# The second half of the modulation, added up among the branches in pieces of 256 columns instead of during the output gate

## The chip, the core and the metric

The kernel runs on one core of one Trainium2 chip. Its time is the device time of one execution in microseconds (us); lower is better. The engines named below are PE (TensorE, the matrix products), DVE (VectorE), ACT (ScalarE), POOL (GpSimd) and SP (SyncE, which here only issues transfers, in the order of its program). Each engine runs its own instructions in the order in which they are written, and waits on counters (semaphores) that the other engines and the transfers raise.

## What is computed

Two blocks in a row on a sequence of 1024 tokens of width 1024. What matters here is in the first block:

```python
mx = silu(c) @ w_ada + b_ada                        # 6 * 1024 numbers
sh1, sc1, ga1, sh2, sc2, ga2 = split(mx, 6)
px = modulate(rmsnorm(x, g_norm1), sh1, sc1) @ w_in
h_mx = bidir_mlstm(...)                             # a scan over chunks, both directions
# branch_merge:
y_f = fft2(px[:, :512]).real @ w_fourier            # Fourier branch
y_m = (sigmoid(px[o columns]) * h_mx) @ w_mlstm     # scan branch, with its output gate
gates = sigmoid(px[last 2048 columns])
merged = gates[:, :1024] * y_f + gates[:, 1024:] * y_m
x = x + ga1 * (merged @ w_out)
hx2 = modulate(rmsnorm(x, g_norm2), sh2, sc2)       # sh2, sc2 are first used here
x = x + ga2 * expert_choice(hx2, ...)               # ga2 is first used here
```

"The second half of the modulation" is sh2, sc2 and ga2: the last 3 * 1024 columns of `silu(c) @ w_ada + b_ada`, 12 MB of `w_ada`. Nothing needs them before the second norm.

## The kernel before

All is float32. A matrix product that needs full accuracy at speed is done in three passes on halves of the numbers: a weight is rounded on ACT (the "hi" half), and DVE takes the difference (the "lo" half), 128 x 2048 numbers at a time (`split_pair`: ACT L1232, DVE L1725). PE then adds hi·hi, hi·lo and lo·hi (`product3`, L693 to L695): 24 products of 512 columns for one bank of results. The results lie in 8 banks, taken in turn; a bank is taken again only when its last reader is done.

The stages around the change, in their order on PE:

- **Output gate** of the scan: for each of 2 halves and 8 tiles of tokens, 24 products of 256 columns (L709 to L711) give one bank; ACT takes the sigmoid (L1244) and DVE multiplies it into the scan's rows `H` (L1738).
- In the same loop of DVE, after each of the first 12 of these 16 products, stands one half step of the modulation: `ada_half` (L1630) takes 4 blocks of 128 rows of `w_ada`, 512 columns wide, multiplies each by its column of `silu_c` and adds it up in `ada_acc` (L1636, L1638). SP brings the 12 pieces of 1 MB in a ring of three (L489).
- PE turns `H` (L719), and then sums `ada_acc` over the partitions by products with ones: two of 512 columns for ga2 (L726) and 16 of one column for sh2 and sc2 (L730). DVE adds the bias (L1746 to L1750).
- **u**: 8 times `product3`, which ACT evacuates (L1258); then the Fourier transform along both axes (L752 to L778), which ends in `FT`.
- **Branches**, 16 steps `n` in 4 groups of 4. In a step PE does `product3` for the f gate and for the m gate ("bg", 24 products each), and then 8 plain float32 products of 512 columns (L796, "by"), 4 for each branch. ACT takes the two sigmoids (L1282). DVE multiplies and adds (L1780, L1782, L1783). Each group has new weights for its gates: SP loads the f part when PE is done with the f gate of the group's last step (L516), and the m part when it is done with the m gate (L518); ACT and DVE split them. On DVE the split of f for the next group stands ahead of step 3, 7 or 11 (`n % 4 == 3`), and the split of m at the head of step 4, 8 or 12 (`n % 4 == 0`). PE waits for them just before the first f and the first m gate of the new group.
- Then the product with `w_out`, the second norm, the routing and the experts.

Of the kernel before, what the change touches and what calls it, by code (L numbers as in the profile page):

```python
# [10 lines left out]
ALU = mybir.AluOpType  # L11
# [3 lines left out]
P = 128  # L15
D = 1024
# [66 lines left out]
KIND_OF |= {name: "modulation" for name in "columns ada_rows mod1 ada_half ga1 ga2 mod2".split()}  # L83
# [8 lines left out]
class Signals:  # L92
# [22 lines left out]
    def landed(self, name, *event):  # L115
        return self.up(name, *event, by=16)
# [30 lines left out]
def place(nc):  # L147
# [82 lines left out]
    t.acc = sb("ada_acc", [P, 3 * D])  # L230
    t.ada_block = sb("ada_block", [P, 2048])
# [11 lines left out]
    t.wr = sb("w_router", [P, KD, 32])  # L243
# [62 lines left out]
def build(nc, A, C, out, scratch):  # L306
# [28 lines left out]
    ada_ring = [as_rows4(t.FT[:, 2 * n:2 * n + 2, :].rearrange("p h n -> p (h n)")) for n in range(2)] + [as_rows4(t.ada_block[:, :])]  # L335
# [74 lines left out]
    def sync_program(sp):  # L410
# [74 lines left out]
        for n in range(12):  # L485
            if n > 2:
                sp.wait_ge(*at("ada_half", 4 + n - 3))
            part, k0 = (4 + n) // 2, 4 * (n % 2)
            sp.dma_start(ada_ring[n % 3], w_ada[:, k0:k0 + 4, halves(4 + part)]).then_inc(*landed(f"ada_ring{n % 3}", 4 + n))  # L489
            if n == 8:  # L490
                sp.wait_ge(*at("o_filled", 0, TT - 1))
                sp.dma_start(cols256(t.half[4]), w_in[:, :, 0:256]).then_inc(*landed("half4", "u"))
# [3 lines left out]
        sp.wait_ge(*at("mod2_filled"))  # L496
        sp.wait_ge(*at("ada_half", 15))
# [10 lines left out]
        for group in range(4):  # L508
            if group < 2:
                for m, name in enumerate(("w_fourier", "w_mlstm")):  # L510
                    sp.dma_start(Y[group][:, m, :, :], by_k(A[name])[:, :, 256 * group:256 * group + 256]).then_inc(*landed(f"half{4 + group}", "y", group, m))
        for group in range(4):
            n = 4 * group + 3
            if group < 3:
                sp.wait_ge(*at("bg_filled", n, 0))
                sp.dma_start(cols256(t.half[2]), w_in[:, :, OFF_BR + 256 * (group + 1):OFF_BR + 256 * (group + 2)]).then_inc(*landed("half2", "f", group + 1))  # L516
                sp.wait_ge(*at("bg_filled", n, 1))
                sp.dma_start(cols256(t.half[0]), w_in[:, :, OFF_BR + D + 256 * (group + 1):OFF_BR + D + 256 * (group + 2)]).then_inc(*landed("half0", "m", group + 1))  # L518
            else:
                for s in range(2):  # L520
                    sp.wait_ge(*at("bg_filled", n, s))
                    sp.dma_start(as_cols(t.wslot[1 - s]), w_out[:, :, halves(s)]).then_inc(*landed(f"wslot{1 - s}", "out"))
            if group < 2:
                sp.wait_ge(*at("by_filled", n, 1))
                for m, name in enumerate(("w_fourier", "w_mlstm")):
                    sp.dma_start(Y[group][:, m, :, :], by_k(A[name])[:, :, 256 * (group + 2):256 * (group + 3)]).then_inc(*landed(f"half{4 + group}", "y", group + 2, m))
# [38 lines left out]
    def tensor_program(pe):  # L565
# [156 lines left out]
        pe.wait_ge(*at("ada_half", 15))  # L722
        for n in range(2):
            b, free = take(("ga2", n), ("ga2", n))
            pe.wait_ge(*free)
            pe.matmul(psum[b][:, :], t.ones[:, :], t.acc[:, 2 * D + n * 512:2 * D + (n + 1) * 512], start=True, stop=True).then_inc(*up("ga2_filled", n))  # L726
        b, free = take(("mod2",), ("mod2", "cols"))
        pe.wait_ge(*free)
        for j in range(16):
            mm = pe.matmul(psum[b][:, j:j + 1], t.acc[:, blocks(j)], t.ones[:, 0:1], start=True, stop=True)  # L730
        mm.then_inc(*up("mod2_filled"))

# [49 lines left out]
        for n in range(16):  # L782
            group, jj, half = n // 4, n // 2 % 2, n % 2
            for m, (name, hi, lo) in enumerate((("f", 3, 2), ("m", 1, 0))):
# [4 lines left out]
                product3(psum[b][:, :], cols256(t.half_r[hi]), cols256(t.half_r[lo]), jj * P, halves(half)).then_inc(*up("bg_filled", n, m))  # L789
            if n % 4 == 0:  # L790
                pe.wait_ge(*at(f"half{4 + group % 2}", "y", group, 1))
# [336 lines left out]
    def scalar_program(ac):  # L1128
# [125 lines left out]
        ac.wait_ge(*at("mod2_filled"))  # L1254
# [304 lines left out]
    def vector_program(ve):  # L1559
# [174 lines left out]
        for i in range(2 * TT):  # L1734
# [4 lines left out]
            if i < 12:  # L1739
                ada_half(4 + i, ada_ring, i % 3, t.acc, 2)  # L1740
# [3 lines left out]
        for n in range(2):  # L1744
            ve.wait_ge(*at("ga2_filled", n))
            ve.tensor_tensor(t.ga2b[:, halves(n)], filled("ga2", n)[:, :], t.ga2b[:, halves(n)], ALU.add).then_inc(*up("ga2", n))  # L1746
        ve.wait_ge(*at("mod2_filled"))
        ve.tensor_tensor(t.mod2[:, 1, :], filled("mod2")[:, 0:8], t.col1[:, 40:48], ALU.add)
        settle(ve.tensor_tensor(t.mod2[:, 0, :], filled("mod2")[:, 8:16], t.col1[:, 48:56], ALU.add), "mod2", "cols")
        ve.scalar_tensor_tensor(t.mod2[:, 0, :], t.mod2[:, 0, :], 1.0, t.col1[:, 8:16], ALU.add, ALU.mult).then_inc(*up("mod2", "scale"))  # L1750
# [19 lines left out]

        for n in range(16):
# [11 lines left out]
            ve.tensor_tensor(MG(n // 2, halves(n % 2)), a, b, ALU.add).then_inc(*up("merged", n))  # L1783

# [491 lines left out]
```

## Time and profile before

| | |
|---|---|
| median of 3 runs | 2143.95 us (2143.63 to 2146.61) |
| the profiled execution | 2143.2 us |
| its span, first to last instruction | 2141.9 us |
| PE busy | 1962.6 us, 92% |
| DVE busy | 1243.3 us, 58% |
| mean granted clock of PE | 0.954 |
| output gate on PE | 390 to 444 us |
| turning of `H` and sums of `ada_acc` on PE | 446 to 464 us |
| u and Fourier on PE | 464 to 569 us |
| branches on PE | 570 to 857 us |

A row of the timeline begins with the start and the duration of a run of like instructions on one engine, then engine, line, operation, what it writes <- what it reads, the shape and the count; in brackets stands the idle time ahead of it and what ended it. Durations of products on PE reach to the modelled end of the last, and so overlap a little with the next row. A float32 product counts as two in the trace, one for each pass. The clock column of a window is the mean granted clock, where 1.00 is the upper level and 0.50 the lower.

### The profile page before, as it was taken

To read this page: it belongs to the slowest core of one execution; us is meant where nothing else is said; L and a number is where in the kernel's file an instruction comes from. 1 tells how busy PE (TensorE), PEld (TensorE's weight loads), DVE (VectorE), ACT (ScalarE), POOL (GpSimd) and SP (SyncE) were. 2 spreads that over 40 slices of the span, in tenths; PEclk is the share of its full clock that TensorE was granted. 3 is DMA by queue.
4 is the path that set the end of the run, shared out by engine and by line. 5 is a ranking of instruction groups with operands and counts; after the bars stand their busy time and mean duration, and the time that the engine had idled before them with its cause. 6 is when DMAs were issued, how large, how long until landed. Compare 5 with 4: busy or idle time off the path is not lost.

```text
span 2141.9 us, 21409 instructions
## 1 busy us (share of the span) xinstructions
PE 1962.6 (92%) x8674; PEld 1470.8 (69%) x8674; DVE 1243.3 (58%) x1432; ACT 840.9 (39%) x1092; POOL 210.5 (10%) x113
## 2 busy tenths in 40 slices
PE   6999978788999999895699999999986999999998
PEld 1444548776566666773488888888865888876786
DVE  1249868941111111547688989898974275894335
ACT  3221135321010110253487878888764322324310
POOL 0100015100000000001211211111210000300003
PEclk9999999889899999996799999999996999999999
DMA  7312030621110112235699999999975111111221
GB/s 278 124 43 79 0 101 1 209 89 59 40 40 20 59 40 75 84 150 202 225 366 389 391 401 378 404 390 400 387 261 180 40 40 40 40 40 40 102 95 79
DMA packets 104212, 341.68 MB, mean 160 GB/s; under 512 B 9201, under 2 KB 42965, under 8 KB 79538
## 3 DMA queue, kind: packets, MB, share of 16 engines
q1 hardware_dynamic: 93266, 313.48, 38.4%
q0 software_dynamic: 4608, 16.78, 3.1%
q10 hardware_dynamic: 6240, 10.05, 1.3%
q8 instruction: 69, 1.13, 0.2%
q14 instruction: 29, 0.24, 0.0%
HBM read 314.84 MB, written 25.21 MB: 159 GB/s over the span
## 4 chain that ended last, share of the span: by engine, by line
PE 69%; DVE 10%; ACT 3%; DMA 2%; issue 2%; ACTq 0%; DVEq 0%
PE bank L916 7%; PE bank L918 7%; PE bank L917 7%; PE bank L796 5%; PE bank L959 4%; PE bank L960 4%; PE bank L961 4%; PE bank L693 3%; PE bank L694 3%; PE bank L695 3%; DVE expert_w_lo L1860 2%; PE bank L1100 2%; PE bank L1102 2%; PE bank L1101 2%; PE bank L838 1%
## 5 line engine op out<-in xcount | busy, mean ns | idle before, releaser
L1860 DVE TENSOR_TENSOR expert_w_lo<-wslot,expert_w_hi 128x2048 fp32r<-128x2048 f32 x188 | 422.1, 2283 | 18.5 <-ACT expert_w_hi L1354 18.2
L1354 ACT CAST expert_w_hi<-wslot 128x2048 fp32r<-128x2048 f32 x192 | 358.5, 1913 | 42.9 <-DMA wslot<-in_experts 42.5
L916 PE MATMUL bank<-expert_w_hi,expert_xT_hi 128*128 128x512 f32 x512 | 202.0, 394 | 5.4 <-DVE expert_xT_lo L1864 5.4
L918 PE MATMUL bank<-expert_w_hi,expert_xT_lo 128*128 128x512 f32 x512 | 200.4, 392 | 0.0
L917 PE MATMUL bank<-expert_w_lo,expert_xT_hi 128*128 128x512 f32 x512 | 200.2, 391 | 0.0
L959 PE MATMUL bank<-XFT_hi,block_w_hi 128*128 128x512 f32 x416 | 170.9, 411 | 5.1 <-DVE block_w_lo L1901 3.7
L960 PE MATMUL bank<-XFT_lo,block_w_hi 128*128 128x512 f32 x416 | 166.2, 400 | 0.0
L961 PE MATMUL bank<-XFT_hi,block_w_lo 128*128 128x512 f32 x416 | 166.1, 399 | 0.0
L693 PE MATMUL bank<-XT_hi,slot_part 128*128 128x512 f32 x320 | 132.9, 415 | 1.5 <-DVE FT L1769 1.5
L694 PE MATMUL bank<-XT_lo,slot_part 128*128 128x512 f32 x320 | 126.5, 395 | 0.0
L695 PE MATMUL bank<-XT_hi,slot_part 128*128 128x512 f32 x320 | 126.5, 395 | 0.0
L637 PE MATMUL bank<-XT,wslot 128*128 128x512 f32 (+1 forms) x320 | 124.1, 550 | 0.0
L916 PEld LDWEIGHTS bank<-expert_w_hi,expert_xT_hi 128*128 128x128 f32 x512 | 96.8, 189 | 25.4 <-DVE expert_xT_lo L1864 5.8
L918 PEld LDWEIGHTS bank<-expert_w_hi,expert_xT_lo 128*128 128x128 f32 x512 | 96.7, 189 | 20.6
L917 PEld LDWEIGHTS bank<-expert_w_lo,expert_xT_hi 128*128 128x128 f32 x512 | 96.8, 189 | 19.7
L1780 DVE TENSOR_TENSOR gate_f<-bank,gate_f 128x512 f32<-128x512 f32 x16 | 11.0, 690 | 166.4 <-PE bank L796 166.4
L637 PEld LDWEIGHTS bank<-XT,wslot 128*128 128x128 f32 x320 | 60.7, 190 | 62.4 <-issue 60.7
L916 PE MATMUL bank<-expert_w_hi,expert_hidT_hi 128*128 128x512 f32 x256 | 102.6, 401 | 0.0
L918 PE MATMUL bank<-expert_w_hi,expert_hidT_lo 128*128 128x512 f32 x256 | 100.0, 391 | 0.0
L917 PE MATMUL bank<-expert_w_lo,expert_hidT_hi 128*128 128x512 f32 x256 | 99.7, 389 | 0.0
L959 PEld LDWEIGHTS bank<-XFT_hi,block_w_hi 128*128 128x128 f32 x416 | 79.2, 190 | 28.1 <-DVE block_w_lo L1901 4.2
L2174 POOL DMA_INDIRECT x_rows<-expert_y,token_of_slot x16 | 67.3, 4205 | 273.3 <-DVE expert_y L1896 273.3
(413 smaller groups left out, 3684.1 us busy)
## 6 DMA issues: line engine op xcount, KB each, us to landing
wslot<-in_experts SPq DMA_DIRECT2D x192, 1024.0 KB, 10.2
wslot<-in_w_in SPq DMA_DIRECT2D x26, 1024.0 KB, 5.2
wslot<-in_w_ada SPq DMA_DIRECT2D x4, 2048.0 KB, 14.1
FT<-in_w_ada SPq DMA_DIRECT2D x8, 1024.0 KB, 6.6
wslot<-in_w_in SPq DMA_DIRECT2D x3, 2048.0 KB, 13.5
x_rows<-in_x SPq DMA_DIRECT2D x8, 512.0 KB, 12.6
H<-in_w_ada SPq DMA_DIRECT2D x4, 1024.0 KB, 5.4
wslot<-ld_rows SPq DMA_DIRECT2D x2, 2048.0 KB, 9.2
```

What stands on the lines that cost most here:

```text
L637: mm = pe.matmul(psum[b][:, 0:n], w[:, k, blocks(h)], t.XT[:, k, c:c + n], start=k == 0, stop=k == KD - 1)
L693: pe.matmul(bank, hi[:, k, c0:c0 + P], t.XH[:, k, cols], start=k == 0, stop=False)
L694: pe.matmul(bank, hi[:, k, c0:c0 + P], XL(k, cols), start=False, stop=False)
L695: mm = pe.matmul(bank, lo[:, k, c0:c0 + P], t.XH[:, k, cols], start=False, stop=k == KD - 1)
L916: pe.matmul(bank[:, :], x_hi[:, kk, :], t.e_hi[r][:, k, :], start=kk == 0, stop=False)
L917: pe.matmul(bank[:, :], x_hi[:, kk, :], t.e_lo[r][:, k, :], start=False, stop=False)
L918: mm = pe.matmul(bank[:, :], x_lo[:, kk, :], t.e_hi[r][:, k, :], start=False, stop=kk == KD - 1)
L959: pe.matmul(psum[b][:, :], wh[:, k, c], t.XFH[:, k, hs], start=k == 0, stop=False)
L960: pe.matmul(psum[b][:, :], wh[:, k, c], t.XFL[:, k, hs], start=False, stop=False)
L961: mm = pe.matmul(psum[b][:, :], wl[:, k, c], t.XFH[:, k, hs], start=False, stop=k == KD - 1)
L1354: ac.copy(t.e_hi[r][:, :, :], e_raw[r]).then_inc(*up("e_hi", n))
L1860: ve.tensor_tensor(t.e_lo[r][:, :, :], e_raw[r], t.e_hi[r][:, :, :].bitcast(F32), ALU.subtract).then_inc(*up("e_lo", n))
```

## The change

`ada_half` is no longer called in the output gate, and the sums and the bias that followed the turning of `H` are gone from there. In their place the 3 * 1024 columns are cut in 12 pieces of 256 columns. In step `n` of the branches, for `n` from 0 to 11, DVE does `ada_part(n)` last: 8 instructions of 128 x 256, one for each block of rows of `w_ada`, each of which waits for the one before. In step `n + 1` PE sums this piece over the partitions between the m gate and the by products (two products of one column for the first 8 pieces, one of 256 columns for the last 4), and DVE adds the bias after `merged`. `ada_acc` is now two buffers of 256 columns. SP loads a piece (1 MB) into columns of `XT` that are free then, when the piece before has been added up.

```diff
@@ sync_program, from the scan to the branches
-        for n in range(12):
-            if n > 2:
-                sp.wait_ge(*at("ada_half", 4 + n - 3))
-            part, k0 = (4 + n) // 2, 4 * (n % 2)
-            sp.dma_start(ada_ring[n % 3], w_ada[:, k0:k0 + 4, halves(4 + part)]).then_inc(*landed(f"ada_ring{n % 3}", 4 + n))
-            if n == 8:
-                sp.wait_ge(*at("o_filled", 0, TT - 1))
-                sp.dma_start(cols256(t.half[4]), w_in[:, :, 0:256]).then_inc(*landed("half4", "u"))
+        sp.wait_ge(*at("o_filled", 0, TT - 1))
+        sp.dma_start(cols256(t.half[4]), w_in[:, :, 0:256]).then_inc(*landed("half4", "u"))
         sp.wait_ge(*at("o_filled", 1, TT - 1))
         sp.dma_start(cols256(t.half[5]), w_in[:, :, 256:512]).then_inc(*landed("half5", "u"))
 
-        sp.wait_ge(*at("mod2_filled"))
-        sp.wait_ge(*at("ada_half", 15))
         sp.dma_start(t.cs[:, :], C["dft_channels"]).then_inc(*landed("dft", 0))
...
+        def ada_parts(first, last):
+            for n in range(first, last):
+                if n:
+                    sp.wait_ge(*at("ada_part", n - 1))
+                sp.dma_start(ada_gap, w_ada[:, :, 3 * D + 256 * n:3 * D + 256 * n + 256]).then_inc(*landed("ada_gap", n))
+
         for group in range(4):
             n = 4 * group + 3
+            ada_parts(4 * group, min(4 * group + 4, 12))
             if group < 3:
                 sp.wait_ge(*at("bg_filled", n, 0))
@@ tensor_program, ahead of u
-        pe.wait_ge(*at("ada_half", 15))
-        for n in range(2):
-            b, free = take(("ga2", n), ("ga2", n))
-            pe.wait_ge(*free)
-            pe.matmul(psum[b][:, :], t.ones[:, :], t.acc[:, 2 * D + n * 512:2 * D + (n + 1) * 512], start=True, stop=True).then_inc(*up("ga2_filled", n))
-        b, free = take(("mod2",), ("mod2", "cols"))
-        pe.wait_ge(*free)
-        for j in range(16):
-            mm = pe.matmul(psum[b][:, j:j + 1], t.acc[:, blocks(j)], t.ones[:, 0:1], start=True, stop=True)
-        mm.then_inc(*up("mod2_filled"))
@@ tensor_program, in a step of the branches, between bg and by
+            if 0 < n <= 12:
+
+                q = n - 1
+                b, free = take(("mod2", q), ("mod2", q))
+                pe.wait_ge(*free)
+                pe.wait_ge(*at("ada_part", q))
+                if q < 8:
+                    for j in range(2):
+                        mm = pe.matmul(psum[b][:, j:j + 1], t.acc[:, q % 2, blocks(j)], t.ones[:, 0:1], start=True, stop=True)
+                else:
+                    mm = pe.matmul(psum[b][:, 0:256], t.ones[:, :], t.acc[:, q % 2, :], start=True, stop=True)
+                mm.then_inc(*up("mod2_filled", q))
@@ scalar_program, ahead of the evacuation of u
-        ac.wait_ge(*at("mod2_filled"))
@@ vector_program, output gate
-            if i < 12:
-                ada_half(4 + i, ada_ring, i % 3, t.acc, 2)
         split_pair(4, 0, "u", 0)
         split_pair(5, 1, "u", 1)
         split_pair(2, 3, "f", 0)
-        for n in range(2):
-            ve.wait_ge(*at("ga2_filled", n))
...
@@ vector_program, ahead of the branches
+        def ada_part(n):
+
+            ve.wait_ge(*at("ada_gap", n))
+            o = t.acc[:, n % 2, :]
+            for k in range(KD):
+                c = t.silu_c[:, k:k + 1]
+                if k == 0:
+                    ins = ve.tensor_scalar(o, ada_gap[:, k, :], c, None, ALU.mult)
+                else:
+                    ins = ve.scalar_tensor_tensor(o, ada_gap[:, k, :], c, o, ALU.mult, ALU.add)
+                if k < KD - 1:
+                    settle(ins, "ada_sum", 4 + n, k)
+            settle(ins, "ada_part", n)
+
+        def modulation_part(q):
+            ve.wait_ge(*at("mod2_filled", q))
+            bank = filled("mod2", q)
+            if q < 8:
+                v, c = 1 - q // 4, 2 * (q % 4)
+                ins = ve.tensor_tensor(t.mod2[:, v, c:c + 2], bank[:, 0:2], t.col1[:, 40 + 2 * q:42 + 2 * q], ALU.add)
+            else:
+                cols = t.ga2b[:, 256 * (q - 8):256 * (q - 8) + 256]
+                ins = ve.tensor_tensor(cols, bank[:, 0:256], cols, ALU.add)
+            settle(ins, "mod2", q)
...
@@ vector_program, at the end of a step of the branches
             ve.tensor_tensor(MG(n // 2, halves(n % 2)), a, b, ALU.add).then_inc(*up("merged", n))
+            if 0 < n <= 12:
+                modulation_part(n - 1)
+            if n < 12:
+                ada_part(n)
```

On PE between the output gate and u, before; the last products of the gate, the turning of `H`, and the sums of `ada_acc` stand ahead of u's first product:

```order
L709 MATMUL bank<-slot_part_73,XT_hi 128x256
L710 MATMUL bank<-slot_part_77,XT_hi 128x256
L711 MATMUL bank<-slot_part_73,XT_lo 128x256
L719 MATMUL bank<-ident,H 128x128 x32
L726 MATMUL bank<-ada_acc,ones 128x512 x2
L730 MATMUL bank<-ones,ada_acc 128x1 x16
L693 MATMUL bank<-XT_hi,slot_part_72 128x512
L694 MATMUL bank<-XT_lo,slot_part_72 128x512
```

The same place on PE now:

```order
L708 MATMUL bank<-slot_part_77,XT_hi 128x256
L709 MATMUL bank<-slot_part_73,XT_lo 128x256
L717 MATMUL bank<-ident,H 128x128 x32
L691 MATMUL bank<-XT_hi,slot_part_72 128x512
L692 MATMUL bank<-XT_lo,slot_part_72 128x512
L693 MATMUL bank<-XT_hi,slot_part_76 128x512
```

The two rows on `ada_acc` are gone, and u's product follows the turning.

On DVE from the end of step 2 of the branches to the head of step 4, before; `slot_part_74<-wslot_70` is the split of f for the second group and `slot_part_72<-wslot_69` that of m:

```order
L1783 TENSOR_TENSOR H<-gate_f_129,memory 128x512
L1725 TENSOR_TENSOR slot_part_74<-wslot_70,slot_part_75 128x2048
L1780 TENSOR_TENSOR gate_f_130<-bank,gate_f_130 128x512
L1782 TENSOR_TENSOR memory<-bank,memory 128x512
L1783 TENSOR_TENSOR H<-gate_f_130,memory 128x512
L1725 TENSOR_TENSOR slot_part_72<-wslot_69,slot_part_73 128x2048
L1780 TENSOR_TENSOR gate_f_129<-bank,gate_f_129 128x512
```

The same place on DVE now:

```order
L1799 TENSOR_TENSOR H<-gate_f_127,memory 128x512
L1779 TENSOR_TENSOR mod_64<-bank,col_55 128x2
L1767 TENSOR_SCALAR ada_acc<-XT,silu_c 128x256
L1769 SCALAR_TENSOR_TENSOR ada_acc<-XT,silu_c,ada_acc 128x256 x7
L1723 TENSOR_TENSOR slot_part_74<-wslot_70,slot_part_75 128x2048
L1796 TENSOR_TENSOR gate_f_128<-bank,gate_f_128 128x512
L1798 TENSOR_TENSOR memory<-bank,memory 128x512
L1799 TENSOR_TENSOR H<-gate_f_128,memory 128x512
L1779 TENSOR_TENSOR mod_64<-bank,col_55 128x2
L1767 TENSOR_SCALAR ada_acc<-XT,silu_c 128x256
L1769 SCALAR_TENSOR_TENSOR ada_acc<-XT,silu_c,ada_acc 128x256 x7
L1723 TENSOR_TENSOR slot_part_72<-wslot_69,slot_part_73 128x2048
```

Nine instructions of the modulation now stand on DVE between the last addition of a step and what follows it; at the end of steps 3, 7 and 11 that is the split of m.

On SP from the start of the branches, before; each row is a transfer of 1 MB (`in_w_in`, the gates' weights) or of 0.5 MB:

```order
L511 DMA wslot_71<-in_w_mlstm 128x4x256
L516 DMA wslot_70<-in_w_in 128x8x256
L518 DMA wslot_69<-in_w_in 128x8x256
L526 DMA wslot_71<-in_w_fourier 128x4x256
L526 DMA wslot_71<-in_w_mlstm 128x4x256
L516 DMA wslot_70<-in_w_in 128x8x256
```

The same place on SP now:

```order
L502 DMA wslot_71<-in_w_mlstm 128x4x256
L507 DMA XT<-in_w_ada 128x8x256 x4
L514 DMA wslot_70<-in_w_in 128x8x256
L516 DMA wslot_69<-in_w_in 128x8x256
L524 DMA wslot_71<-in_w_fourier 128x4x256
L524 DMA wslot_71<-in_w_mlstm 128x4x256
L507 DMA XT<-in_w_ada 128x8x256 x4
```

Four pieces of `w_ada` now stand ahead of the load of f of the next group, in each of the first three groups.

## Rows read from the trace of the kernel before

**Rows 1.** The page, part 4: shares of the chain that ended last

```profile
PE 69%; DVE 10%; ACT 3%; DMA 2%; issue 2%; ACTq 0%; DVEq 0%
```

**Rows 2.** Windows (length, busy time by engine, granted clock, DMA share, GB/s): sums, u, branches

```profile
457.50:464.20 6.70, 6.70 (x34) 6.70 (x32) 0.69 (x1) 0.00 (x0) 0.00 (x0) 0.50 0.00 0
464.20:472.50 8.30, 8.30 (x27) 6.60 (x27) 0.42 (x4) 0.01 (x1) 0.00 (x0) 0.68 0.05 16
580.00:800.00 220.00, 220.00 (x793) 148.99 (x792) 38.12 (x42) 25.99 (x31) 0.00 (x0) 1.00 0.12 39
```

**Rows 3.** Timeline of PE, from the output gate to u

```profile
445.90 3.71 PE L719 MATMUL bank<-ident,H 128*128 128x128 f32 x32 [1.55 <-DVE H L1738]
453.90 3.75 PE L726 MATMUL bank<-ada_acc,ones 128*128 128x512 f32 x4 [4.29 <-ACT OT L1251]
457.45 6.83 PE L730 MATMUL bank<-ones,ada_acc 128*128 128x1 f32 x32
464.13 0.77 PE L693 MATMUL bank<-XT_hi,slot_part 128*128 128x512 f32 x1
```

**Rows 4.** Timeline of ACT, same stretch

```profile
432.94 0.38 ACT L1244 ACTIVATE o_gate<-bank 128x256 f32<-128x256 f32 x1 [2.50 <-PE bank L711]
...
449.58 3.70 ACT L1232 CAST slot_part<-wslot 128x2048 fp32r<-128x2048 f32 x2 [2.40 <-DMA wslot<-in_w_in]
453.18 2.04 ACT L1251 COPY OT<-bank 128x512 f32<-128x512 f32 x4
```

**Rows 5.** Chain of waits: by products of step 3; one-column products of the Fourier stage

```profile
567.17 0.98 PE bank L777 x8
...
636.95 6.87 PE bank L796 x16
```

**Rows 6.** Groups by line and form, PE, 60 to 300 us

```profile
L637 PE MATMUL bank<-XT,wslot 128*128 128x256 f32 x64 | 14.5, 379 | 0.0
```

**Rows 7.** Timeline of DVE, end of step 3 and head of step 4

```profile
639.46 2.29 DVE L1725 TENSOR_TENSOR slot_part<-wslot,slot_part 128x2048 fp32r<-128x2048 f32 x1 [11.95 <-ACT slot_part L1232]
...
643.85 0.69 DVE L1782 TENSOR_TENSOR memory<-bank,memory 128x512 f32<-128x512 f32 x1 [1.50 <-PE bank L796]
644.58 0.69 DVE L1783 TENSOR_TENSOR H<-gate_f,memory 128x512 f32<-128x512 f32 x1
645.19 2.28 DVE L1725 TENSOR_TENSOR slot_part<-wslot,slot_part 128x2048 fp32r<-128x2048 f32 x1
```

**Rows 8.** Timeline of PE: the first product of step 4's m gate

```profile
649.11 0.39 PE L693 MATMUL bank<-XT_hi,slot_part 128*128 128x512 f32 x1
```

**Rows 9.** Groups by line and form, DVE, 160 to 850 us (count, busy us, mean ns)

```profile
L1738 DVE TENSOR_TENSOR H<-H,o_gate 128x256 f32<-128x256 f32 x16 | 6.6, 424 | 0.5
...
L1667 DVE SCALAR_TENSOR_TENSOR conv_acc_ctx<-gctx,col,conv_acc_ctx 128x256 f32<-128x256 f32 x8 | 3.9, 484 | 0.3
...
L1665 DVE TENSOR_SCALAR conv_acc_ctx<-gctx,col 128x256 f32<-128x256 f32 x4 | 1.4, 353 | 0.1
...
L1748 DVE TENSOR_TENSOR mod<-bank,col 128x8 f32<-128x8 f32 x1 | 0.2, 166 | 5.9 <-PE bank L730 5.9
```

**Rows 10.** Timeline of SP and of ACT: load and split at the group's end

```profile
631.54 0.37 SPq L516 DMA_DIRECT2D wslot<-in_w_in  x1
...
642.26 1.90 ACT L1232 CAST slot_part<-wslot 128x2048 fp32r<-128x2048 f32 x1 [2.83 <-DMA wslot<-in_w_in]
```

**Rows 11.** The page, part 6: median us from issue to landing (last number)

```profile
wslot<-in_w_in SPq DMA_DIRECT2D x26, 1024.0 KB, 5.2
```

**Rows 12.** Windows: one load of f, and three stretches around gaps of PE

```profile
632.50:636.50 4.00, 4.00 (x19) 3.34 (x18) 0.00 (x0) 0.00 (x0) 0.00 (x0) 1.00 0.85 262
1948.90:1951.90 3.00, 0.03 (x1) 0.04 (x1) 1.33 (x3) 1.60 (x3) 0.00 (x0) 0.84 0.00 0
1951.90:1957.80 5.90, 5.90 (x7) 2.48 (x8) 3.68 (x3) 3.40 (x4) 0.00 (x0) 0.50 0.01 1
2021.50:2024.40 2.90, 0.05 (x1) 0.00 (x1) 1.38 (x2) 1.21 (x2) 0.00 (x0) 1.00 0.54 141
```

More of the change, by code:

```diff
@@ L82 @@
 KIND_OF |= {name: "step" for name in "ada_sum conv_sum cell_zero den norm1_rs norm2_rs norm3_rs af_max af_sum af_rs top_step g_stats g_aggr g_rs conv_a amax_raw arecip pool_step crs ln_step t2 mixb at x2t xr_ve".split()}
-KIND_OF |= {name: "modulation" for name in "columns ada_rows mod1 ada_half ga1 ga2 mod2".split()}
+KIND_OF |= {name: "modulation" for name in "columns ada_rows mod1 ada_half ga1 ada_part mod2".split()}
 KIND_OF |= {name: "scan_ve" for name in "kw p h cell h_gated".split()}
@@ L229, in place @@
     t.og = [sb(f"o_gate{n}", [P, 256]) for n in range(2)]
-    t.acc = sb("ada_acc", [P, 3 * D])
-    t.ada_block = sb("ada_block", [P, 2048])
     t.XL_all = sb("XT_lo", [P, KD, TA], F32R, at=x0)
@@ L242, in place @@
     t.tmp = [sb(f"attn_tmp{n}", [P, 512], at=None if n else behind_mg) for n in range(2)]
-    t.wr = sb("w_router", [P, KD, 32])
+    t.acc = sb("ada_acc", [P, 2, 256], at=free)
+    t.wr = sb("w_router", [P, KD, 32], at=made["ada_acc"])
     t.red = sb("softmax_red", [P, 2, TT, 1])
@@ L334, in build @@
     ada_in_h = [as_rows4(t.H[:, 4 * n:4 * n + 4, :].rearrange("p a b -> p (a b)")) for n in range(2)]
-    ada_ring = [as_rows4(t.FT[:, 2 * n:2 * n + 2, :].rearrange("p h n -> p (h n)")) for n in range(2)] + [as_rows4(t.ada_block[:, :])]
+    ada_gap = t.XT[:, :, 0:NCTX]
     ld_x = [t.wslot[d][:, :].rearrange("p (h n) -> p h n", h=NH) for d in range(2)]
@@ L1743, in vector_program @@
         split_pair(2, 3, "f", 0)
-        for n in range(2):
-            ve.wait_ge(*at("ga2_filled", n))
[L1746 to L1750, printed above, removed]
         ve.memset(UO[:, :, 0:1], 0.0)
@@ L1769, in vector_program @@
             ve.tensor_copy(t.FT[:, gi, 512:513], filled("p5", gi)[:, 0:1]).then_inc(*up("ft5", gi))
+        def ada_part(n):
[20 more added lines that the diff above has]
+            settle(ins, "mod2", q)
+            if q == 7:
+                ve.scalar_tensor_tensor(t.mod2[:, 0, :], t.mod2[:, 0, :], 1.0, t.col1[:, 8:16], ALU.add, ALU.mult).then_inc(*up("mod2", "scale"))
         for n in range(16):
```

## The prediction

> **What bounds the kernel now.** I read the page first, for the chain that ended last: 69% of it is PE [rows 1], so a move pays only where PE waits or works for what is moved. Then windows of the three stages that the change touches [rows 2], then the timelines of PE, ACT, DVE and SP at the places where the order changes. The reader is to see two things. Between the output gate and u, PE stands idle for 4.29 us and then spends 10 us on the sums of `ada_acc`, at the lower clock (0.50) [rows 2, 3]. In the branches PE is busy for 220.00 of 220.00 us at the upper clock [rows 2]: whatever is put between its products there lengthens them one to one, and DVE, busy for 38 us of these 220, has room on average, though perhaps not at each place.
>
> **What the removal gives.** In the output gate itself, nothing: ACT waits 2.50 us for PE ahead of each sigmoid of the 12 tiles that had a half step beside them until the last few [rows 4], so PE sets the pace and DVE's half steps lie beside it. The last tile does come late from DVE, so that PE waits 1.55 us for it ahead of the turning [rows 3], but what follows on ACT waits for the second load of u's weights, until 449.58, and that load waits for PE alone. Behind the turning of `H`, PE's next result needs a bank that ACT frees with its first copy of `OT`, begun at 453.18 after two splits [rows 4]; that is what L726 waited for until 453.90 [rows 3]. Now u's first product takes that bank, after the same copy. Its weights are split by then. So u starts at 453.90 in place of 464.13 [rows 3]: **-10.2 us**. The clock does not change this: it is low at the start of u in both cases, and u's first product has 8.30 us at a mean of 0.68 [rows 2] whichever way PE came to it. All that follows up to the branches hangs on u and moves along. What could shrink the term is a later start of u: if it had to wait for four of ACT's copies and not for one, 2.04 us [rows 4], it would be -8.2; nothing here lets it start sooner, since the copy doesn't move.
>
> **What PE gets in the branches.** Eight times two products of one column, each two passes; the nearest row at the upper clock is that of the Fourier stage, 8 passes in 0.98 us [rows 5], so 8 * 4 * 0.1225 = 3.9 us. Four times one product of 256 columns: 64 such passes took 14.5 us [rows 6], 0.227 each, so 4 * 2 * 0.227 = 1.8 us. Together **+5.7 us**. From above: if the clock were low all along, the rows removed, 6.83 and 3.75 us [rows 3]: 10.6. From below: half of these, 5.3, less what is hidden. The window of the one-column products has weight loads for 6.70 of 6.70 us [rows 2], so there the load is the price. The Trainium skill (TensorE: Matmul & The Clock Gate, Step-by-step: what each phase is for) says that PE pulls the next weights in while the current product runs; by that the first load of each pair would vanish behind the 512 columns ahead of it, and this sum would be 4.7 in place of 5.7. I keep 5.7.
>
> **What DVE gets, and who waits.** At the end of each step: one addition of bias, 0.17 us, one multiplication, 0.35, and seven multiply-adds, 0.48 each [rows 9], with 0.04 us between dependent ones (644.58 after 643.85 + 0.69) [rows 7]. That is 0.17 + 0.35 + 3.39 + 9 * 0.04 = 4.3 us. In most steps it is hidden: DVE has nothing to do until the next by product, more than 10 us later. But at the end of steps 3, 7 and 11 the split of m for the next group is queued behind it. Before, this split ran from 645.19 to 647.47 [rows 7], and PE's first product of the new m gate came at 649.11 [rows 8]: 1.64 us to spare. Now it begins 4.3 later and ends at 651.74; PE stands still for 651.74 - 649.11 = 2.6 us, 2.7 with the handover. PE's own new products come ahead of by in step 3, so they move both sides alike.
>
> The f split can come late too. SP takes piece 3 when `ada_part(2)` ends; one step earlier than [rows 7] the addition ended at 627.5, so this is at 631.7, and only behind it comes the load of f that used to go out at 631.54 [rows 10]. One such load alone lands after 5.2 us [rows 11] and moves its bytes within 4.0 us [rows 12]; behind another of its size it lands 2.7 (at the peak of the same window, an estimate) to 4.0 us later, at 639.6 to 640.9. With ACT's 1.90 [rows 10] and DVE's 2.29 [rows 7] f is ready at 643.8 to 645.1, where PE wants it at 644.3 (the end of the by products, 643.82 [rows 5], and 0.49 for the new ones), and DVE's multiplications wait behind it. This pushes the split of m by 0 to 1.4 us more. m itself is loaded in time: ACT had it split by 644.16 [rows 10], and DVE now comes to it at 649.5. So each of three stops costs 2.7 to 4.1; I take 3.1, near the lower end, since f is just about in time. At the third one the bias is 256 wide, 0.42 in place of 0.17 [rows 9]: 3 * 3.1 + 0.3 = **+9.6 us**, from 8.4 to 12.6. If the 4.3 us of DVE were hidden after all it would be 0.
>
> **The clock after a stop.** Of two gaps of about this length in the trace, one of 2.9 us left the clock at 1.00; one of 3.0 us let it fall, and the next 5.9 us of products ran at 0.50 [rows 12], which is 2.95 us lost. So three stops cost 0 to 8.9 us; I take one fall, **+2.9 us**. The Trainium skill (TensorE: Matmul & The Clock Gate, What's actually happening) says that the gate looks at PE's activity in a rhythm of its own which no kernel restarts; by that the same stop may fall in one run and not in the next, as these two gaps differ.
>
> **The rest at nothing.** The bytes of `w_ada` are the same 12 MB, and the branches use 12% of the transfer engines [rows 2]. The first piece goes out behind the loads for the by products, and has a whole step until DVE needs it. A bank of the new sums comes round after eight takes, more than a step later, when its addition is done. The modulation is complete after step 12, long before the second norm.
>
> **Sum.** -10.2 + 5.7 + 9.6 + 2.9 = +8.0 us on the profiled execution's 2143.2, that is 2151.2; that execution was 0.75 below the median of the three, so on the median I say 2151.5 us.
>
> **Rivals.**
> - *The stops are short and the clock holds.* f is in time, each stop costs 2.7, and no gap lets the clock fall: -10.2 + 5.3 + 8.4 = +3.5, about 2147.5. For it: the gap that left the clock alone, and that f's margin is near zero and not below. Against: three stops must all pass. This counts as no change.
> - *The split of m is not late.* It is decided by whether DVE's work between `merged` and the split stays under the 1.64 us to spare. Then the stops vanish: -10.2 + 5.7 = -4.5, 2139.5, faster. For it only that no row has this very instruction on this tile; against it the same form at 0.48 us, times seven, in an order which cannot change.
> - *f becomes the wait.* If the piece of `w_ada` and f share the transfer engines so that both land at the end, or PE's wait for f comes ahead of the m gate by 1 to 2 us, three stops grow by 1.5 each: 2151.5 + 4.5 = 2156. For it: both go out within 0.5 us of each other, three times. Against: f had 2.1 us to spare, ready at 641.75 where the by products ended at 643.82 [rows 5, 7].
> - *The change doesn't free PE*, because u would wait for the splits or copies of ACT longer than to 453.90: then the gain is 8.2 and not 10.2 and the sum 2153.5, within the forecast's own range.
>
> **How the numbers follow.** A difference under 0.2%, 4.3 us, can't be told from none. The forecast, with its own range from 2148.5 to 2154.5, gets 0.55; f as the wait 0.14; short stops with the clock up 0.22; no late split 0.09. So slower 0.69, same 0.22, faster 0.09. The range leaves out most of the last case and a tail above: 2142.5 to 2157.
>
> **What would show it.** Right: u's first product about 10 us earlier; no row on `ada_acc` between `H` and u; three idle times of PE of about 3 us at the first m product of steps 4, 8 and 12, released by DVE's split; steps of 17.8 + 0.5 us otherwise. Wrong: PE without a gap there (the burst on DVE is shorter than I count, or the split is not behind it); a gap at the first f product (the transfer decides); rows of the new sums well off 0.5 us; u no earlier.

## The result, and the profile after

| | before | after |
|---|---|---|
| median | 2143.79 us (2142.36 to 2146.61, 4 runs) | 2155.32 us (2153.61 to 2160.03, 4 runs) |
| the profiled execution, its span | 2143.2, 2141.9 us | 2153.61, 2152.3 us |
| mean granted clock of PE | 0.954 | 0.953 |

The ratio of after to before is 1.0056, with an interval from 1.0037 to 1.0075: the change makes the kernel slower, by 11.5 us on the medians and by 10.4 us between the two profiled executions. The forecast was 2151.5 us, slower, in a range from 2142.5 to 2157. The times of kernels are medians without one slow execution each of three of the later kernels (3401, 2582 and 7034 us).

The chain that ended last, from the page of after, has the same shape as [rows 1], with less of it on PE and more on DVE and DMA:

```profile
PE 63%; DVE 13%; DMA 4%; ACT 3%; issue 3%; ACTq 0%; SPq 0%; DVEq 0%
```

PE from the output gate to u, in the timeline of after (start, us, then as in [rows 3]):

```profile
446.46 3.71 PE L717 MATMUL bank<-ident,H 128*128 128x128 f32 x32 [0.99 <-DVE H L1736]
456.38 0.76 PE L691 MATMUL bank<-XT_hi,slot_part 128*128 128x512 f32 x1 [6.21 <-DVE slot_part L1723]
```

The two rows on `ada_acc` of [rows 3] are gone, and u begins at 456.38 instead of 464.13. The name in the bracket is that of the last semaphore by the profile, a split of u's second half on DVE. But in PE's program u's first product waits only for the first half, which DVE had split by 450.06, and for a bank from ACT; so ACT shows what u really waits for. Its rows of the same stretch answer to [rows 4]:

```profile
452.06 3.70 ACT L1231 CAST slot_part<-wslot 128x2048 fp32r<-128x2048 f32 x2 [4.32 <-DMA wslot<-in_w_in]
455.66 3.98 ACT L1250 COPY OT<-bank 128x512 f32<-128x512 f32 x8
```

u starts 0.72 us after ACT's first copy of `OT` began, as L726 did before (453.18, 453.90). But ACT's split waits for the second load of u's weights until 452.06, not until 449.58. SP issued it at 445.50:

```profile
445.50 0.37 SPq L487 DMA_DIRECT2D wslot<-in_w_in  x1
```

That is 6.56 us from issue to ACT; before, it was 5.2.

The windows of the branches in after (length, busy time of PE, PEld, DVE, ACT, POOL, granted clock, DMA share, GB/s), first the one that answers to the third of [rows 2]:

```profile
580.00:800.00 220.00, 211.99 (x771) 144.22 (x769) 83.36 (x149) 25.13 (x29) 0.00 (x0) 0.98 0.28 91
```

PE is no longer busy all along: 8.0 us of these 220 are idle, and the clock is 0.98 where it was 1.00. DVE's busy time has more than doubled. Where the 8 us lie, the waits of PE from 555 to 865 us show (us in total, times, the longest):

```profile
PE bank L691 <- DVE slot_part L1723: 8.6, 4, 2.9
```

Four waits for a split, of which the timeline of PE has these (the fourth is 0.38 us for an f gate, at 792.13); the first row is the last f product ahead of the first stop:

```profile
641.73 0.39 PE L693 MATMUL bank<-XT_hi,slot_part 128*128 128x512 f32 x1
644.78 0.66 PE L691 MATMUL bank<-XT_hi,slot_part 128*128 128x512 f32 x1 [2.67 <-DVE slot_part L1723]
...
722.49 0.47 PE L691 MATMUL bank<-XT_hi,slot_part 128*128 128x512 f32 x1 [2.66 <-DVE slot_part L1723]
...
800.75 0.47 PE L691 MATMUL bank<-XT_hi,slot_part 128*128 128x512 f32 x1 [2.92 <-DVE slot_part L1723]
```

These are the first m products of steps 4, 8 and 12. DVE's timeline at the first of them answers to [rows 7]:

```profile
633.99 2.29 DVE L1723 TENSOR_TENSOR slot_part<-wslot,slot_part 128x2048 fp32r<-128x2048 f32 x1 [10.22 <-ACT slot_part L1231]
636.20 0.68 DVE L1796 TENSOR_TENSOR gate_f<-bank,gate_f 128x512 f32<-128x512 f32 x1
636.80 0.68 DVE L1798 TENSOR_TENSOR memory<-bank,memory 128x512 f32<-128x512 f32 x1
637.51 0.69 DVE L1799 TENSOR_TENSOR H<-gate_f,memory 128x512 f32<-128x512 f32 x1
638.12 0.15 DVE L1779 TENSOR_TENSOR mod<-bank,col 128x2 f32<-128x2 f32 x1
638.31 0.36 DVE L1767 TENSOR_SCALAR ada_acc<-XT,silu_c 128x256 f32<-128x256 f32 x1
638.70 3.61 DVE L1769 SCALAR_TENSOR_TENSOR ada_acc<-XT,silu_c,ada_acc 128x256 f32<-128x256 f32 x7
642.35 2.29 DVE L1723 TENSOR_TENSOR slot_part<-wslot,slot_part 128x2048 fp32r<-128x2048 f32 x1
```

Read it from below: the split of m begins at 642.35, without a pause behind 4.2 us of modulation (638.12 to 642.35); it ends at 644.64, and PE, whose f products ended at 642.12, goes on at 644.78. In [rows 7] the split began at the end of the addition. ACT had the m half ready at 636.87 (the last row below), so the transfer of m is not what is late:

```profile
631.99 1.90 ACT L1231 CAST slot_part<-wslot 128x2048 fp32r<-128x2048 f32 x1 [2.20 <-DMA wslot<-in_w_in]
634.97 1.90 ACT L1231 CAST slot_part<-wslot 128x2048 fp32r<-128x2048 f32 x1 [1.08 <-DMA wslot<-in_w_in]
```

Then the windows around these stops, each stop followed by the products behind it:

```profile
642.20:644.80 2.60, 0.01 (x1) 0.05 (x1) 2.40 (x2) 0.60 (x1) 0.00 (x0) 1.00 0.51 132
644.80:647.00 2.20, 2.20 (x6) 1.72 (x7) 0.00 (x0) 0.00 (x0) 0.00 (x0) 0.52 0.91 321
647.00:652.00 5.00, 5.00 (x22) 4.07 (x20) 0.00 (x0) 0.00 (x0) 0.00 (x0) 0.87 0.00 0
...
722.50:730.60 8.10, 8.10 (x30) 6.45 (x31) 0.00 (x0) 0.60 (x1) 0.00 (x0) 0.79 0.25 89
...
800.80:808.00 7.20, 7.20 (x25) 5.76 (x26) 0.00 (x0) 0.00 (x0) 0.00 (x0) 0.76 0.01 2
```

The clock is 1.00 in the first stop and 0.52 right behind it (the lower level is 0.50), and the means of 0.79 and 0.76 behind the other two show a stretch at the lower level there too. What one stop costs in all can be read from PE's sums over the partitions, one for each step, which also give PE's own new work:

```profile
592.52 0.50 PE L785 MATMUL bank<-ones,ada_acc 128*128 128x1 f32 x4
610.73 0.50 PE L785 MATMUL bank<-ones,ada_acc 128*128 128x1 f32 x4
628.94 0.50 PE L785 MATMUL bank<-ones,ada_acc 128*128 128x1 f32 x4
651.92 0.50 PE L785 MATMUL bank<-ones,ada_acc 128*128 128x1 f32 x4
...
784.29 0.59 PE L787 MATMUL bank<-ada_acc,ones 128*128 128x256 f32 x2
807.90 0.59 PE L787 MATMUL bank<-ada_acc,ones 128*128 128x256 f32 x2
```

An undisturbed step lasts 18.21 us (592.52 to 610.73), 0.45 more than the 17.76 of before. The step with the first stop lasts 651.92 - 628.94 = 22.98, which is 4.77 more, in three parts:

- The stop. The bracket counts 2.67 us from the modelled end of the last f product, 642.12. But these products follow each other every 0.23 us and the last began at 641.73, so the next was due at 641.96: the stop is 2.82.
- The lower clock. The two windows behind the stop lose 2.20 * 0.48 + 5.00 * 0.13 = 1.7 us.
- The f gate ahead of the stop, 0.25 us that no bracket shows: PE's second f product begins 7.79 us after the sum (636.73), and in the undisturbed step 7.54 after it (618.27, behind 610.73).

The second such step lasts 23.09 (stop 2.82, clock 1.7, f gate 0.37), the third 23.61 (3.08, 1.7 and 0.6, of which 0.38 stand in a bracket). So the branches, from the first gate product to the product with `w_out`, take 312.84 us where they took 292.53.

### The profile page after: what moved, and what is told of

It is laid out like the page before. It is cut to its first block, busy times and chain, and to the rows that moved or that the text cites. A ratio compares the mean times of both kernels' runs of the same rounds, so it can differ in the third digit from the quotient of the medians.

```text
span 2152.3 us, 21487 instructions
## 1 busy us (share of the span) xinstructions
PE 1966.5 (91%) x8678; PEld 1472.9 (68%) x8678; DVE 1253.9 (58%) x1488; ACT 841.0 (39%) x1092; POOL 229.8 (11%) x113
## 4 chain that ended last, share of the span: by engine, by line
PE 63%; DVE 13%; DMA 4%; ACT 3%; issue 3%; ACTq 0%; SPq 0%; DVEq 0%
PE bank L915 6%; PE bank L917 6%; PE bank L916 6%; PE bank L795 4%; PE bank L958 4%; PE bank L959 4%; PE bank L960 4%; PE bank L691 3%; DVE expert_w_lo L1880 3%; PE bank L692 3%; PE bank L693 3%; DMA wslot<-in_experts 2%; PE bank L1099 2%; PE bank L1100 2%; PE bank L1101 2%
## 5 line engine op out<-in xcount | busy, mean ns | idle before, releaser
L2194 POOL DMA_INDIRECT x_rows<-expert_y,token_of_slot x16 | 87.1, 5445 | 267.8 <-DVE expert_y L1916 267.8
```

## The experiments

Two theories of the stops were put against each other. **A**: DVE's modulation, ahead of the split of m in the same engine's order, makes the stop. **B**: the transfers do, since the pieces of `w_ada` delay the load of f, f delays DVE, and so the split of m. For the rest of the sum there were two more questions: whether the clock falls after each stop, and why u begins later than counted. The eight runs came in two groups of four, and each ratio is to the kernel before, run on the same chip in the same group (medians 2143.94 and 2144.52).

**The split of m ahead of the modulation** (split_first). All work is kept; only DVE's order changes.

```diff
-            if n % 4 == 0 and group:
-                split_pair(0, 1, "m", group)
...
             ve.tensor_tensor(MG(n // 2, halves(n % 2)), a, b, ALU.add).then_inc(*up("merged", n))
+            if n % 4 == 3 and group < 3:
+                split_pair(0, 1, "m", group + 1)
             if 0 < n <= 12:
                 modulation_part(n - 1)
```

> The changed kernel, but at the end of steps 3, 7 and 11 DVE splits the next group's m weights before the addition of the bias and ada_part, and no longer behind them. Theory A (PE stops since this split is queued behind 4.3 us of modulation on DVE, and the clock falls after each stop): the three stops of 2.67, 2.66 and 2.92 us go, and with them the falls of the clock, 2.1 to 2.5 us each: about 15 us less than the changed kernel, 2140, which is 3.5 below the kernel before. Theory B (the stops come from the transfers, since the pieces of w_ada go out ahead of the gates' weights): nothing of that is changed here, so 2153 to 2156 with the same stops.

Measured: 2141.19 us, ratio 0.9983 (0.9973 to 0.9993). DVE's timeline at the same place:

```profile
638.39 0.69 DVE L1797 TENSOR_TENSOR H<-gate_f,memory 128x512 f32<-128x512 f32 x1
639.00 2.28 DVE L1723 TENSOR_TENSOR slot_part<-wslot,slot_part 128x2048 fp32r<-128x2048 f32 x1
641.20 0.15 DVE L1779 TENSOR_TENSOR mod<-bank,col 128x2 f32<-128x2 f32 x1
641.39 0.35 DVE L1767 TENSOR_SCALAR ada_acc<-XT,silu_c 128x256 f32<-128x256 f32 x1
641.78 3.61 DVE L1769 SCALAR_TENSOR_TENSOR ada_acc<-XT,silu_c,ada_acc 128x256 f32<-128x256 f32 x7
```

and the window of the branches:

```profile
580.00:800.00 220.00, 219.62 (x810) 149.63 (x810) 84.39 (x150) 25.73 (x30) 0.00 (x0) 1.00 0.28 91
```

The same instructions, the same transfers, DVE as busy as in after; with the split first, no stop at an m gate is left, and the clock is 1.00. This shows A. B falls as the cause of the stops: what it can do is seen in the three steps at a group's end, which last 18.53 to 18.64 instead of 18.21, since the f gate goes on 0.3 to 0.4 us later there.

**Half of the modulation ahead of the split** (half_burst). At steps 3, 7 and 11 only 4 of the 8 blocks are added up before the split of m, and 4 behind it.

```diff
             if n % 4 == 0 and group:
                 split_pair(0, 1, "m", group)
+                ada_part(n - 1, 4)
...
             if n < 12:
-                ada_part(n)
+                ada_part(n, 0, 4 if n % 4 == 3 else KD)
```

> The changed kernel, but at steps 3, 7 and 11 only four of the eight instructions of ada_part stand ahead of the split of m, the other four behind it. Theory A: each stop is shorter by 4 * 0.52 = 2.1 us, so 0.6 to 0.8 us stay, too short for the clock to fall: 6.2 and 6.8 us less, 2142.3. If the clock falls after short stops too, only the 6.2 go: 2149. Theory B: no change, 2153 to 2156.

Measured: 2143.91 us, ratio 1.0000 (0.9991 to 1.0009). PE's stops are 0.59, 0.57 and 0.82 us; behind the first and the third the clock is 1.00, and behind the second too (716.2 to 724):

```profile
643.00:650.00 7.00, 7.00 (x31) 5.19 (x30) 1.05 (x3) 0.60 (x1) 0.00 (x0) 1.00 0.45 150
...
791.00:800.00 9.00, 9.00 (x34) 6.30 (x34) 1.53 (x4) 0.60 (x1) 0.00 (x0) 1.00 0.01 2
```

The stop follows the length of what stands ahead of the split: four multiply-adds less take about 2.1 us from it. Against after, the three steps with stops last 19.39, 19.30 and 19.92 us in place of 22.98, 23.09 and 23.61, 11.1 less in sum. 8.25 - 1.98 = 6.3 of these are the stops, which leaves 4.8 for the three falls of the clock, 1.6 each. The ratios differ by 0.0056, 12 us.

**Six of the eight blocks ahead** (six_ahead), with 6 in place of 4 in that edit.

> The changed kernel with six of the eight instructions of ada_part ahead of the split of m at steps 3, 7 and 11, and two behind it. The stops should be 2.67 - 2 * 0.52 = 1.6 us. After stops of 2.65 to 2.94 us the clock fell each time, after 0.6 to 0.8 us never. If a stop of 1.6 us lets it hold: 2155.3 - 3.1 - 6.8 = 2145.4. If it falls every time: 2152.

Measured: 2147.89 us, ratio 1.0023 (1.0012 to 1.0035). The stops are 1.63, 1.63 and 1.85 us, and behind each of them:

```profile
645.70:652.00 6.30, 6.30 (x29) 5.21 (x30) 0.73 (x2) 0.50 (x1) 0.00 (x0) 1.00 0.52 166
720.60:727.00 6.40, 6.35 (x29) 5.25 (x30) 0.78 (x2) 0.53 (x1) 0.00 (x0) 1.00 0.48 164
796.20:803.00 6.80, 6.77 (x23) 5.49 (x24) 0.77 (x2) 0.00 (x0) 0.00 (x0) 0.75 0.01 2
```

The clock held behind the first two and fell behind the third. The "each time" in the expectation was a misreading: behind the longest of those stops, the 2.94 us of dft_late (below), it had held.

**The load of f ahead of the fourth piece** (f_first). SP now issues three pieces, then the load of f, then the fourth piece.

```diff
-            ada_parts(4 * group, min(4 * group + 4, 12))
+            ada_parts(4 * group, min(4 * group + 3, 12))
             if group < 3:
                 sp.wait_ge(*at("bg_filled", n, 0))
                 sp.dma_start(cols256(t.half[2]), ...)
+                ada_parts(4 * group + 3, 4 * group + 4)
```

> The changed kernel, but in each of the first three groups SP sends the load of f ahead of the group's last piece of w_ada and not behind it. Theory A (the burst on DVE delays the split of m): the split of f comes 2.7 to 4 us sooner, DVE's multiplications of steps 3, 7 and 11 wait for the by products alone, and each stop shrinks by 0.3 to 0.4 us, 2.3 us and a fall of the clock staying: 2154. Theory B (the transfers make the stops): the stops go, 2140.

Measured: 2148.22 us, ratio 1.0030 (1.0017 to 1.0044). The stops became 2.58, 2.58 and 2.81 us, only 0.1 us shorter each where A had said 0.3 to 0.4: the place of the load hardly matters to them, which speaks against B once more. The delay at the f gate is gone, so that the first step lasts 22.65 us and not 22.98. What the trace shows beside it is the clock behind these three stops:

```profile
646.30:653.00 6.70, 6.64 (x22) 5.36 (x23) 0.00 (x0) 0.00 (x0) 0.00 (x0) 0.75 0.31 110
723.60:730.00 6.40, 6.37 (x29) 5.25 (x30) 0.00 (x0) 0.54 (x1) 0.00 (x0) 1.00 0.32 112
799.60:806.00 6.40, 6.38 (x21) 5.12 (x22) 0.00 (x0) 0.00 (x0) 0.00 (x0) 0.73 0.01 3
```

Two stops of the same 2.58 us, at the same place of a group, ended differently; their steps last 22.65 and 21.07 us, so the fall cost 1.6. The Trainium skill (TensorE: Matmul & The Clock Gate, What's actually happening) calls the gate variable from run to run, since no kernel sets its rhythm; these rows show the like within one run. So f_first's shorter time is not shown to be the load's doing: one fall less is 1.6 us by itself, and the profiled execution, 2152.93, is the slowest of nine, so that how often the clock fell in the others is not known.

**The Fourier tables later** (dft_late). To see why u begins later than counted, the three loads of Fourier tables, which the change lets go out 0.4 us behind the load of u's second weights, wait for u's first bank.

```diff
+        sp.wait_ge(*at("u_filled", 0, 0))
         sp.dma_start(t.cs[:, :], C["dft_channels"]).then_inc(*landed("dft", 0))
```

> The changed kernel, but the three small loads for the Fourier stage wait until PE's first product of u is done, as they did by another wait before the change. In the changed kernel they go out right behind the second load of u's weights, which took 6.4 us to land in place of 5.2, and u began at 456.4 where 454.9 was due (all of the changed kernel's start was 1.0 later). If the small loads hold it up: u 1.2 to 1.4 us earlier, 2154. If the load is slower for another reason: 2155.3.

Measured: 2151.45 us, ratio 1.0038 (1.0024 to 1.0053). The load of u's weights reached ACT after 5.0 us instead of 6.5. Taken alone this would show that the tables held it up. By the other runs it doesn't: with the tables right behind the load, half_burst has 5.0 us too, and with them late split_first_f_first has 6.5. Over the ten profiles it is 5.0 to 5.2 in three of the four with the tables late and in one of the six with them right behind, and 6.5 to 7.0 in the others. The tables may have a part in it; the cause stays open.

Nor is the shorter time u's. The branches of this profile begin at 561.96, those of after at 561.42; but they last 311.16 us and not 312.84, since behind the third stop the clock held. The stops are 2.66, 2.65 and 2.94 us; the windows behind them are, with the row of the third:

```profile
645.50:652.00 6.50, 6.48 (x22) 5.18 (x23) 0.00 (x0) 0.00 (x0) 0.00 (x0) 0.74 0.31 108
723.00:730.00 7.00, 6.96 (x24) 5.57 (x25) 0.00 (x0) 0.00 (x0) 0.00 (x0) 0.76 0.29 103
...
801.24 0.47 PE L692 MATMUL bank<-XT_hi,slot_part 128*128 128x512 f32 x1 [2.94 <-DVE slot_part L1724]
...
801.20:808.00 6.80, 6.76 (x28) 5.37 (x29) 0.00 (x0) 0.60 (x1) 0.00 (x0) 1.00 0.01 2
```

**All three edits together** (split_first_f_first): the split of m first, the load of f first, the tables late.

> The m split first, the load of f ahead of the group's last piece, and the three small loads behind u's first product. From the kernel with the m split first alone, 2141.3: the first steps of the groups lose the 0.35 us that they lasted longer there (three times), and u begins 1.5 us earlier: 2138.8. PE's new products, 5.5 us, stay.

Measured: 2140.24 us, ratio 0.9985 (0.9972 to 0.9997). Nothing waits from 580 to 800 us, and each step with sums lasts 18.21 us, those at a group's end too:

```profile
580.00:800.00 220.00, 220.00 (x813) 150.37 (x812) 85.07 (x151) 25.41 (x30) 0.00 (x0) 1.00 0.29 91
```

The load of f moved ahead does give back the 0.3 to 0.4 us of a group's end once the stops are gone. The intervals of this kernel and of split_first overlap almost wholly, so the two small edits are not told apart from nothing.

**The second half left out** (left_out). No piece of `w_ada` is loaded for it, nothing is added up or summed, and the second norm's modulation is the bias alone.

```diff
-            ada_parts(4 * group, min(4 * group + 4, 12))
...
-            if 0 < n <= 12:
+            if False:
                 q = n - 1
```

> The second half of the modulation is left out: no loads of w_ada for it, no ada_part, no sums on PE; the shift, scale and gate are the bias alone. So only what the output gate and the stretch behind it gain by the change is left. Expected from the trace of the changed kernel: the branches begin 8.6 to 9.5 us earlier than before and take as long as before, so 2134 to 2135. The difference to the kernel with the m split first is then PE's new products, 5.5 us; if the pieces cost more than their products (transfers, waits), the difference is larger.

Measured: 2134.72 us, ratio 0.9958 (0.9943 to 0.9973). The branches take 291.63 us, a little less than the 292.53 of before, without a stop. It is what the removal is worth by itself: 9 us on the ratio, against a predicted 10.2. Split_first, which does all the work but without the stops, is 6.5 us above it; PE's own sums are 5.5 of that, and three group ends of 0.35 us another 1.0. (The interval of either ratio is 2 to 3 us to each side.)

**Another place for the same sums** (sums_behind_u). The kernel before has PE idle for 5.52 us behind u, ahead of the Fourier products, until the sine table has landed:

```profile
515.98 9.65 PE L752 MATMUL bank<-dft_channels,FT 128*128 128x128 f32 x64 [5.52 <-DMA wslot<-const_dft_sin]
```

So this kernel starts from the one before, leaves the half steps in the output gate, where they lie beside PE's work, and moves only PE's sums and DVE's bias: from between the turning of `H` and u to behind u. To keep `ada_acc` that long, sh2 and sc2 are added up in columns of `XT` and ga2 in `memory`.

```diff
@@ tensor_program: u's products now stand ahead of
+            pe.matmul(psum[b][:, :], t.ones[:, :], acc_ga2[:, halves(n)], start=True, stop=True).then_inc(*up("ga2_filled", n))
...
+            mm = pe.matmul(psum[b][:, j:j + 1], acc_mod[:, j // 2, blocks(j % 2)], t.ones[:, 0:1], start=True, stop=True)
@@ scalar_program, ahead of the evacuation of u
-        ac.wait_ge(*at("mod2_filled"))
@@ sync_program, ahead of the Fourier tables
-        sp.wait_ge(*at("mod2_filled"))
-        sp.wait_ge(*at("ada_half", 15))
+        sp.wait_ge(*at("u_filled", 0, 0))
```

> The kernel before, with DVE's half steps in the output gate as they were, but the sums over the partitions moved on PE from ahead of u to behind it, where PE waits 5.5 us for the load of the sine table. (The sums kept meanwhile lie in tiles that are free then; the three small loads for the Fourier stage go out behind u's first product.) If the gain of the change is only the place of these sums: u starts 10.2 us earlier, the sums (two products of 512 columns and 16 of one) take 3.4 + 1.9 = 5.3 us at the upper clock and lie in the wait: 2133.7. If the clock falls during them, 1 to 2 us more. If they push the Fourier stage out in full: 2139.

Measured: 2130.81 us (2129.11 to 2135.49), ratio 0.9954 (0.9938 to 0.9971), faster than before and after. PE's timeline behind u:

```profile
501.01 1.88 PE L733 MATMUL bank<-memory,ones 128*128 128x512 f32 x4
502.73 3.63 PE L737 MATMUL bank<-ones,XT 128*128 128x1 f32 x32
506.72 7.38 PE L752 MATMUL bank<-dft_channels,FT 128*128 128x128 f32 x64 [0.36 <-DMA wslot<-const_dft_sin]
```

The sums fill the idle time: the sine table still ends the wait, but only 0.36 us of it is left. Two things come on top. At the upper clock the sums take 5.4 us (to 506.36, where the wait begins) and not the 10 of [rows 3]. And the 64 Fourier products behind them take 7.38 us in place of 9.65, since the clock stays up without the idle time ahead of them; in the nine other profiles, behind 5.5 to 5.8 us of idle time, they take 9.3 to 9.7. The windows over these products, of before and then of this kernel:

```profile
516.00:526.00 10.00, 10.00 (x69) 9.78 (x70) 2.40 (x4) 2.34 (x4) 0.00 (x0) 0.76 0.01 2
```

```profile
506.70:514.00 7.30, 7.28 (x64) 7.21 (x64) 2.80 (x7) 2.34 (x4) 0.00 (x0) 1.00 0.01 2
```

## Why the prediction was right, and where a size was off

The mechanism was the predicted one, at the three places named, and the kernel is slower. Term by term, from the two profiled executions:

| | predicted | measured |
|---|---|---|
| u begins earlier | -10.2 | -8.6 (at the first gate product; -7.75 at u) |
| PE's new sums | +5.7 | +5.5 |
| three stops, with what f adds | +9.6 | +9.9 (8.7 of stops, 1.2 at the f gates) |
| the clock behind them | +2.9 | +5.1 |
| not resolved, in the branches | | -0.2 |
| behind the branches | 0 | -1.4 |
| sum | +8.0 | +10.4 |

- **u.** That u would take the bank in place of L726, behind ACT's first copy, came true (0.72 us behind its start in both). The step that failed is "the copy doesn't move": it begins 2.48 us later. 1.4 of these are the load of u's weights, 6.56 us in place of 5.19 (444.39 to 449.58); the other 1.1 are that it was issued later, since in this execution PE was 1.0 us behind already when it came to the output gate (391.02, before 390.06). The estimate took the landing of a transfer from one profile as fixed; the runs have it at 5.0 to 7.0. "The clock does not change this" was not quite so either: in the first 8.3 us of u the clock is now 0.75 on the mean (456.45 to 464.75) and not the 0.68 of [rows 2], which gives u 0.6 of the 0.85 us that come back until the first gate product.
- **PE's sums.** Four passes of one column take 0.50 us, for 8 of the pieces 0.45 of a step, and a piece of 256 columns 0.47; 8 * 0.45 + 4 * 0.47 = 5.5. The rule of the Trainium skill (TensorE: Matmul & The Clock Gate, Step-by-step: what each phase is for) that the next weights are pulled in during the current product was weighed in the prediction, where it gave 4.7. The trace agrees that the first load begins ahead (at 592.30, its product at 592.52), but in the time little of it is seen: the step grew by 0.45 us, where the prediction counted 0.49 without the rule and 0.37 with it.
- **The stops.** DVE's modulation is 4.23 us long (4.3 predicted), PE had 1.64 to spare, and the stop is 2.67 by the bracket and 2.82 from where the next product was due (2.7 predicted without a late f). The 0.4 us that were put on top of each for f are there, but mostly not in the stop: f was ready at 636.28 (633.99 + 2.29), about when the by products ended, and PE lost 0.25, 0.37 and 0.6 us at its three f gates; in f_first it loses nothing there. So this term was right, +9.9 for +9.6. That the modulation made the stops and f did not is what split_first and f_first showed.
- **The clock** is the term that was mis-sized, and with it most of what is missing: one fall in three was taken, at 2.9 us; there were three, at 1.7 each. The value lies in the range given for it, 0 to 8.9. A fall cost less than the 2.95 us of [rows 12]: there the clock stayed low for 5.9 us, here it is up again before 652 (the mean is 0.87 from 647). That there were three and not two is, as far as the runs show, luck of this execution: behind like stops the clock held once in dft_late and once in f_first.
- **The rest** was put at nothing. From the product with `w_out` (874.26, before 862.51: 11.75 later) to the end, after is 1.4 us shorter than before. It is the clock again, at the two gaps of [rows 12], in code that the change leaves as it was:

```profile
1951.87 6.60 PE L1071 MATMUL bank<-arena,ga2b 128*128 128x512 f32 x8 [2.99 <-ACT arena L1510]
```

```profile
1963.60 3.70 PE L1070 MATMUL bank<-arena,ga2b 128*128 128x512 f32 x8 [2.99 <-ACT arena L1508]
```

  Before (first row), the clock fell behind this gap; in after (second row) it held behind the same gap, 2.9 us less. Behind the other gap, 2.88 us in both, it held before and fell in after: fourteen products take 4.65 us there (from 2033.24) and took 3.07 (from 2024.43), 1.6 more. So this term is luck, and so is that it nearly cancels the 1.6 us that u fell short.

Of the rivals, "the split of m is not late" did not happen, but split_first, which makes it true, came out at 2141.19 against the 2139.5 worked out for it. "The stops are short and the clock holds" needs all three to pass, and no profile with stops of this length has more than one that did. And "f becomes the wait" gives nearly the measured time, 2156, by a mechanism that isn't there at that size: f costs 0.25 to 0.6 us at each of the three places, not 1.5 on top of the 0.4.

## What to carry to other kernels

DVE was busy for 17% of the branches. An engine like that has room for more, but not at every place: before work is put at the end of a step, look for what stands behind it in the same engine's order and how much time that has to spare. Here 4.2 us ahead of a 1.64 us margin made a stop of 2.8 us three times; the same work behind the split made none. And when work must leave a critical place, look first for an idle stretch of the engine that does it: the 10 us of sums, 5.4 at the upper clock, went into a 5.5 us wait that was there already.

## What the runs showed of the hardware

- How the clock answers to a stop of PE between two busy stretches: after 0.57 to 0.82 us it held (the three of half_burst); after 1.63 it held twice, and after 1.85 it fell (six_ahead); after 2.58 it fell once and held once, and after 2.81 it fell (f_first); after 2.65 to 2.92 it fell behind each of the three of after and behind two of dft_late, but held behind its third, 2.94; behind the gap of 2.99 us in the second block it fell in before and held in after. In the branches a fall cost 1.6 to 1.7 us of PE. A stop's price there is therefore its length or its length and 1.7 us, and the length does not decide it alone.
- One load of 1 MB, the same columns of `w_in` into the same place, with at most three small loads issued right behind it, reached its reader after 5.0 to 5.2 us in four profiles and 6.5 to 7.0 in six.
- 64 products took 9.65 us behind an idle stretch of 5.5 us and 7.38 behind work, with the clock at 1.00: filling the wait gave 2.3 us on top of the place for what was put there.
